# Key and value projections spread among the first head's scores, and the prompt's scores moved ahead of the preceding head's output

### What does this kernel compute?

```python
ckv = _rmsnorm(u_kv, kv_norm_g)                      # (tokens, 256)
# the sample also reads 128 cached context rows:
ckv_keys = jnp.concatenate([ctx_ckv, ckv], axis=1)
kr_keys  = jnp.concatenate([ctx_krope, k_rope], axis=1)
kv = (ckv_keys @ w_ukv).reshape(b, s, N_HEADS, D_NOPE + D_V)   # 4 heads, 128 + 128
k_nope, v = kv[..., :D_NOPE], kv[..., D_NOPE:]

s = (jnp.einsum('bqhd,bkhd->bhqk', qn_b, k_nope)
     + jnp.einsum('bqhr,bkr->bhqk', qr_b, k_rope))
p = jax.nn.softmax(s.astype(jnp.float32) * ATT_SCALE, axis=-1)
o = jnp.einsum('bhqk,bkhd->bqhd', p, v)
...
out = jnp.concatenate([conv_out, att], axis=-1) @ w_out
return out, ckv, k_rope       # ckv and k_rope of the prompt are outputs too (the state)
```

### What does the change do?

For head 0 the order of TensorE's groups becomes `k0 k1 S0 S1 v0 v1 S2 S3 v2 v3 S4 v4 v5 k2 k3 T0 T1 T4`; before, it was `k0` to `k3`, `v0` to `v5`, and then the scores. For heads 1 to 3 the prompt's scores (`S9` for head 1) stand ahead of the output of the head before them. ScalarE reads the groups out in the same order, so that its copies of keys and values stand inside the loop over heads, behind its wait for `state_out`. The semaphore `proj_act` is gone; scores wait for the keys of their own head and the outputs for `v5`. The transfer of the output projection's weights waits for `k3`, now the last of the projections, instead of `v5`.

```diff
     names = []
+    if h == 0:
+        names += ["k0", "k1"]
     if h < H:
         names += [f"S{h * NT}", f"S{h * NT + 1}"]
     if h:
         names += [f"T{(h - 1) * NT + 2}", f"T{(h - 1) * NT + 3}"]
+    else:
+        names += ["v0", "v1"]
     if h < H:
         names += [f"S{h * NT + 2}", f"S{h * NT + 3}"]
+    if h == 0:
+        names += ["v2", "v3"]
+    if h < H:
+        names.append(f"S{h * NT + 4}")
     if h:
         names.append(f"O{h - 1}")
+    else:
+        names += ["v4", "v5", "k2", "k3"]
     if h < H:
-        names += [f"S{h * NT + 4}", f"T{h * NT}", f"T{h * NT + 1}", f"T{h * NT + 4}"]
+        names += [f"T{h * NT}", f"T{h * NT + 1}", f"T{h * NT + 4}"]
     return names
...
-    names += ["state"] + [f"k{h}" for h in range(H)] + [f"v{t}" for t in range(KT)]
+    names.append("state")
...
-            landed(sp, "v5")
+            landed(sp, "k3")
             sp.wait_ge(rows_ready, 6)
             sp.wait_ge(state_out, 32)
...
             act.dma_start(state_ckv[0, 0], sto[:, 0:KVL]).then_inc(state_out, 16)
             act.dma_start(state_krope[0, 0], sto[:, KVL:]).then_inc(state_out, 16)
-            for h in range(H):
-                name = f"k{h}"
-                landed(act, name)
-                act.activation(kn[:, h, TP + PAST:], pp(name)[:, 0:TS], ACT.Copy)
-                free(act.activation(kn[:, h, 0:TP + PAST], pp(name)[:, 512:512 + TP + PAST], ACT.Copy), name)
-            for t in range(KT):
-                name = f"v{t}"
-                landed(act, name)
-                free(act.activation(vv[:, t, :], pp(name)[:, 0:512], ACT.Copy), name)
-            act.drain().then_inc(proj_act, 1)
             act.wait_ge(state_out, 32)
...
                 for name in head_groups(head):
                     kind, n = name[0], int(name[1:])
                     g = pp(name)
-                    if kind == "S":
+                    if kind == "k":
+                        landed(act, name)
+                        act.activation(kn[:, n, TP + PAST:], g[:, 0:TS], ACT.Copy)
+                        free(act.activation(kn[:, n, 0:TP + PAST], g[:, 512:512 + TP + PAST], ACT.Copy), name)
+                    elif kind == "v":
+                        landed(act, name)
+                        free(act.activation(vv[:, n, :], g[:, 0:512], ACT.Copy), name)
+                    elif kind == "S":
...
-            for h in range(H):
+            def keys(h):
+
                 both(f"k{h}", ...)
-            for t in range(KT):
+
+            def values(t):
+
                 name = f"v{t}"
...
-            pe.wait_ge(proj_act, 1)
-            pe.wait_ge(proj_dve, 1)
...
                 begin(pe, name)
+                emptied(pe, f"v{KT - 1}")
                 for m in range(h * NT, (h + 1) * NT):
                     emptied(pe, f"T{m}")
...
             for h in range(H + 1):
+                if h == 0:
+                    keys(0)
+                    keys(1)
+                    pe.wait_ge(proj_dve, 1)
                 if h < H:
+                    emptied(pe, f"k{h}")
                     scores(h, (0, 1))
                 if h:
                     turned((h - 1) * NT + 2)
                     turned((h - 1) * NT + 3)
+                else:
+                    values(0)
+                    values(1)
                 if h < H:
                     scores(h, (2, 3))
+                if h == 0:
+                    values(2)
+                    values(3)
+                if h < H:
+                    prompt_scores(h)
                 if h:
                     head_output(h - 1)
+                else:
+                    values(4)
+                    values(5)
+                    keys(2)
+                    keys(3)
                 if h < H:
-                    prompt_scores(h)
                     turned(h * NT)
                     turned(h * NT + 1)
                     turned(h * NT + 4)
```

More of the change, by code:

```diff
@@ L366, in hybrid_layer @@
         cachekv_ready, state_out = sem("cachekv_ready"), sem("state_out")
-        proj_act, proj_dve = sem("proj_act"), sem("proj_dve")
+        proj_dve = sem("proj_dve")
         max_ready, p_ready = sem("max_ready"), sem("p_ready")
```

### Where does the old version spend its time?

One profiled execution on the slowest core, in us unless ns is written; L12 is line 12 of the kernel. 1 busy time (PEld: TensorE's weight loads), 2 busy tenths in 40 slices (PEclk: granted clock), 3 DMA queues, 4 the chain that ended last, 5 costly groups with the idle time before them and its releaser, 6 DMA issues.

```text
span 701.9 us, 9338 instructions
## 1 busy us (share of the span) xinstructions
PE 583.8 (83%) x3734; PEld 339.9 (48%) x3734; DVE 264.5 (38%) x455; ACT 150.9 (21%) x301; POOL 81.2 (12%) x100
## 2 busy tenths in 40 slices
PE   0899999999999889989999474899899898777720
PEld 0666666555555445544455362455455454434300
DVE  2315999999743244402232460011011010100017
ACT  3320000112425344422223310101101100110125
POOL 6000002200000000001111026021121121110001
PEclk9999999999999989999999867999999999999965
DMA  9999943000007810045213951689999999999859
GB/s 339 350 393 404 405 164 140 14 0 1 1 1 276 317 74 1 1 143 217 120 61 127 420 222 26 240 348 423 421 426 423 421 424 423 423 425 424 357 212 270
DMA packets 47635, 173.33 MB, mean 247 GB/s; under 512 B 5738, under 2 KB 12235, under 8 KB 35290
## 3 DMA queue, kind: packets, MB, share of 16 engines
q1 hardware_dynamic: 39856, 158.47, 56.2%
q0 software_dynamic: 6448, 12.54, 5.6%
q10 hardware_dynamic: 1274, 1.52, 0.6%
HBM read 162.79 MB, written 17.06 MB: 256 GB/s over the span
## 4 chain that ended last, share of the span: by engine, by line
PE 61%; DMA 16%; SPq 9%; DVE 4%; ACT 3%; another core or an unknown queue 2%; issue 2%; DVEq 1%; ACTq 1%; POOLq 0%
PE ps L1365 14%; PE ps L1631 10%; PE ps L1696 8%; SPq L480 8%; DMA arena<-in_w_up 5%; PE ps L1712 5%; DMA arena<-in_w_down 5%; PE ps L1366 4%; PE ps L1429 3%; DMA arena<-in_w_ada 3%; PE ps L1383 3%; PE ps L1599 3%; PE ps L1567 3%; PE ps L1370 2%
## 5 line engine op out<-in xcount | busy, mean ns | idle before, releaser
L1696 PE MATMUL ps<-arena 128*64 128x256 f32 x992 | 112.7, 384 | 19.9 <-ACT arena L944 11.2
L1365 PE MATMUL ps<-arena 128*128 128x512 f32 x216 | 111.1, 596 | 0.7 <-issue 0.6
L1696 PEld LDWEIGHTS ps<-arena 128*64 128x64 f32 x992 | 72.8, 138 | 62.9 <-issue 12.8
L1074 DVE SCALAR_TENSOR_TENSOR arena<-arena 128x655 f32<-128x655 f32 x116 | 95.9, 906 | 0.4 <-issue 0.2
L1712 PE MATMUL ps<-arena 128*64 128x512 f32 x256 | 61.9, 627 | 18.4 <-ACT arena L944 12.9
L1370 PE MATMUL ps<-cst,arena 128*128 128x128 f32 (+2 forms) x349 | 52.8, 297 | 24.7 <-DVE arena L1013 16.1
L1631 PE MATMUL ps<-arena 128*128 128x512 f32 x160 | 69.2, 593 | 0.9 <-ACT arena L896 0.9
L1366 PEld LDWEIGHTS ps<-arena 128*128 128x128 f32 x216 | 41.0, 190 | 51.6 <-issue 51.6
L1370 PEld LDWEIGHTS ps<-cst,arena 128*128 128x128 f32 (+2 forms) x349 | 43.9, 179 | 37.3 <-issue 30.2
L1311 DVE TENSOR_TENSOR arena<-arena,ps 128x256 f32<-128x256 f32 x16 | 6.7, 421 | 116.8 <-ACT arena L950 116.8
L1326 DVE COPY arena<-ps 128x1024 f32<-128x1024 f32 x15 | 18.4, 1224 | 84.2 <-PE ps L1712 84.2
(11 more groups left out here) (269 smaller groups left out, 604.5 us busy)
## 6 DMA issues: line engine op xcount, KB each, us to landing
arena<-in_w_up SPq DMA_DIRECT2D x15, 2048.0 KB, 28.9
arena<-in_w_down SPq DMA_DIRECT2D x15, 2048.0 KB, 27.5
arena<-in_w_gate SPq DMA_DIRECT2D x14, 2048.0 KB, 27.0
arena<-in_w_ada SPq DMA_DIRECT2D x12, 2048.0 KB, 13.0
arena<-y_d SPq DMA_DIRECT2D x10, 512.0 KB, 7.2
arena<-in_w_out SPq DMA_DIRECT2D x1, 4096.0 KB, 12.6
arena<-ada_d SPq DMA_DIRECT2D x8, 512.0 KB, 8.0
x<-in_w_gate SPq DMA_DIRECT2D x2, 2048.0 KB, 25.9
```

The costliest lines, as they stand in the source:

```text
L1074: ins = dve.scalar_tensor_tensor(dst, src, w, dst, ALU.mult, ALU.add)
L1365: mm(pp(name)[:, 0:TS], lhs(k), rhs_s(k), start=k == 0, stop=k == steps - 1)
L1696: last = mm(ps[a:a + ROWS, s, n * FE:(n + 1) * FE], src[:, k, a:a + ROWS], w[:, j, k * FE:(k + 1) * FE], start=k == 0, stop=k == KD - 1)
```

### How long did it take before?

| what | us |
|---|---|
| median of 3 executions (700.96 to 704.25) | 702.93 |
| the profiled execution, own time | 703.74 |
| its span in the trace | 701.9 |
| TensorE busy | 583.8 (83%) |
| VectorE busy | 264.5 (38%) |
| ScalarE busy | 150.9 (21%) |

### What was expected?

The prediction took TensorE to set the pace where the change acts. Added costs of 13.1 us (10.1 idle, 3 fallen clock) less a gain of 7.9 us made it 5.2 us slower: 708.1 us, range 703.5 to 712.5.

### What happened to the run time?

New time over old: 1.0052, so slower.

| | us | n |
|---|---|---|
| kernel before, median (700.96 to 705.72) | 703.79 | 17 |
| changed kernel, median (705.19 to 710.67) | 707.47 | 17 |
| profiled execution of the changed kernel: own time, span | 710.04, 708.2 | |

The ratio is 1.0052, with a 95% interval of 1.0037 to 1.0067: the change makes the kernel 0.5% slower, 3.7 us by the medians.

What follows compares the result with a forecast made beforehand.

Steps and rivals of the forecast that it cites:

- the cost of the fallen clock: TensorE after its idle time before head 0's first scores: the clock falls, for 3 us more.
- the gain of the later heads: Three waits for the prompt's probabilities, 0.5 us each; the last head's turns into a wait for ScalarE's copies: 1.0 us saved.
- The main cause: ScalarE's wait for the state's stores now stands ahead of the copy of head 0's keys, delaying the scores to 228.8 us.
- The idle time of 10.1 us: TensorE has nothing to do from the end of its second group of keys, 218.7, to the first scores, 228.8 us.
- The reason for the late store: The last store of the state lands 9.9 us after issue since the expert weights' transfers run beside it.
- What the change removes in head 0: The copies' wait (0.72 us), softmax gaps (1.71 and 2.0 us) and 2.4 us of fallen clock go: 6.9 us.
- 13.1 less 7.9: Whole kernel: 10.1 us idle and 3 us of fallen clock, less the whole gain: 5.2 us slower.
- The other side: Stores land before TensorE runs dry, nothing waits, the whole gain stays: 695 us; chance of faster 0.10.
- the whole gain: In the attention, head 0's 6.9 us and the later heads' 1.0 us together: 7.9 us.

### Why was the prediction right, and which of its terms were off?

The prediction said 708.1 us, 5.2 us slower than the kernel before. Measured were 707.47 us against 703.79, 3.7 us slower (interval of the ratio 1.0037 to 1.0067). The direction and the cause were right; two terms of the sum were off, both toward a slower kernel: the cost of the fallen clock was put too high and the gain of the later heads too low. That 708.1 and 707.47 us lie only 0.6 us apart is in part luck: the 5.2 us were added to a first median of 702.93 us, and over 17 executions the kernel before has 703.79.

**The main cause.** The change put ScalarE's copies of keys and values behind its wait for the stores of the state. The copy of head 0's keys, on which the first scores depend, stood before that wait until then. In the changed kernel TensorE finished its second group of keys and then stood idle for 9.97 us. With that one wait taken out and all else of the change kept, the kernel took 695.91 us, where the kernel before took 704.39 beside it (ratio 0.9888, interval 0.9854 to 0.9922). TensorE's idle time was then 0.37 us. With nothing changed in the kernel before but this wait put ahead of the copies, it took 708.56 us (ratio 1.0066, interval 1.0032 to 1.0100). So the new order of the work is a gain of 8 us, and the wait, which the diff shows only as a line of context, turned it into a loss.

**The idle time of 10.1 us.** The prediction read it from the trace of before, as the time from the end of TensorE's second group of keys to the landing of the last store and the copy behind it. Measured: 9.97 us. A wait that had ended long before anyone looked at it left its length in the trace all the same, in the time from issue to landing.

**The reason for the late store.** The prediction blamed the transfers of expert weights. With these held back until the stores had landed, the 32 KB store took 1.6 us instead of 10.1 and the kernel 697.01 us. The Trainium skill, page "DMA: Bandwidth & Descriptors", section "Issuing engines are not separate DMA queues", says that transfers started by different engines run on the same 16 DMA engines and interleave. The trace agrees: between 222 and 228 us, 305 packets of the loads and 280 of the stores passed, with the DMA engines busy throughout. That is how the small store came to take so long. Its packets stood for the most part behind those of a 128 KB store, 288 in both, and a packet of the loads of some 8 KB went by for about each of them, which is some 6 of the 10 us. In another 3 us, ahead of that, only loads moved; the reason for these isn't shown.

**The fallen clock, put at 3 us: too much.** This is the term that missed on the side of the costs. The granted clock was 1.00 before TensorE went idle, 0.50 (the level of 1.2 GHz) when it started again, and 1.00 (2.4 GHz) from 236 us on. The first scores took 4.50 us, and 2.40 in the kernel without the wait: 2.1 us. The Trainium skill, page "TensorE: Matmul & The Clock Gate", section "What's actually happening", says that the array is gated to 1.2 GHz when idle and runs at 2.4 GHz when busy; the trace agrees with both levels. How much the low clock costs doesn't follow from the idle time: in the kernel before with the wait put ahead of the copies, 4.73 us of idle time were followed by 2.85 us of loss, more than here after 9.97. In both traces the loss is about half of the time for which matmuls ran at the low clock: 230.3 to about 234.5 us here, and 228.3 to about 233.9 us there (estimates from the mean clocks of 0.87 in 234 to 236 us and 0.53 in 232 to 234 us). Why it rose again just then isn't shown, and each of the two losses was seen in one execution.

**What the change removes in head 0, put at 6.9 us.** The waits of 0.72, 1.71 and 2.04 us and the fallen clock behind them are gone: the whole attention fell from 95.2 to 86.9 us once ScalarE's wait was out, 8.3 us in all. Less the 1.7 us of the later heads, and with the new idle time of 0.4 us added back, that is 7.0 us. The term was right in size, but not in its parts. It held 2.4 us for the fallen clock, and the trace of before shows 2.0: 1.4 in head 1's first scores and 0.6 in five transposes that took 1.33 us where five at full clock took 0.76. Beside the idle times of 4.5 us that leaves some 0.5 us, which fits three pauses that each cost 0.14 us more than their idle time, as in the later heads.

**The later heads, put at 1.0 us: too little.** The prediction counted two idle times of 0.52 us and nothing for the last head, whose gain was to turn into a wait for ScalarE's copies. With only the prompt's scores moved ahead, the step from head to head fell from 16.62 to 15.96 us, 0.66 each time and not 0.52, as the transposes that the pause had split now run through in one piece. The last stretch, from the second pair of transposes of head 2 to the output projection, fell by 0.4 us (21.09 to 20.68) although TensorE's wait for ScalarE grew from 1.04 to 1.32 us. Together 1.7 us, in that kernel's trace and in the changed kernel's; the time of that kernel, 0.9993 of before (0.9965 to 1.0022), is too coarse to show it.

**The sum.** In the attention, idle time and clock cost 9.97 plus 2.1, 12.1 us, less what is gained: 7.0 and 1.7, so 3.4 us, as the two traces show (98.6 less 95.2). The 7.0 was read as what the other terms leave, so this is how the 3.4 us divide and no check of them. The prediction had 13.1 less 7.9. What follows the attention did move with it as a whole: it took 1.5 us more in the trace, within the spread of 2.7 us among the six traces.

**The other side.** The prediction's strongest way out, at 695 us, was that the stores land before TensorE runs dry. They didn't, but the two kernels in which nothing waits long for them ran at 695.91 and 697.01 us. So the whole gain, put at 7.9 us, was sized rightly to about half a microsecond (8.3 in the attention, 8.5 by the medians without the wait).

### What carries over to other kernels?

When work is moved within one engine's stream, read also the lines that stay: a wait that was free where it stood can hold up all that is moved behind it. Look up in the trace of before when each such wait would have ended, by the landing of its transfer, and not only who waited for it. A small store issued beside large loads can land late, as it did here: let nothing on the path wait for it, or hold the loads back for the microseconds it needs.

### What did the runs show of the hardware?

A store of 32 KB took 9.5 to 10.1 us from issue to landing beside 6 MB of loads, and 1.6 us with these held back. The packets of the stores and of the loads passed nearly one for one (280 and 305 in 6 us), though a packet of the loads held some 8 KB and one of the stores 0.6 KB on average.

An idle time of 1.48 us on TensorE left its granted clock at 1.00; one of 4.73 us ended with it at 0.50. In the kernel before, a shorter one did so too. Its windows over the first pause in head 0's transposes, the five transposes behind it and the second pause:

```profile
243.90:245.62 1.72, 0.01 (x1) 0.00 (x1) 1.57 (x5) 0.88 (x2) 0.00 (x0) 0.96 1.03 422
245.62:246.95 1.33, 1.33 (x5) 0.92 (x5) 1.01 (x4) 0.88 (x2) 0.00 (x0) 0.50 1.05 428
246.95:248.98 2.03, 0.00 (x0) 0.03 (x1) 1.21 (x5) 1.16 (x4) 0.00 (x0) 0.50 0.91 371
```

The clock was down to 0.50 when the first pause, of 1.71 us, had ended; the second, of 2.04 us, only followed. So no length of pause from which the clock falls comes out of these traces. The loss didn't grow with the pause either: 2.1 us after 9.97, 2.85 us after 4.73, each in one execution.
